# Issuing the store of each tile's values from ScalarE instead of GpSimd, in an eight-core streaming encoder layer

## The chip, the cores and the metric

The kernel runs on the 8 cores of one Trainium2 chip. Each core runs the same program on its own inputs; the cores do not talk to each other. A run's time is the device time of the slowest core, in microseconds (us). The profile is one execution, recorded by the hardware profiler on every core; where no core is named, a row is of the slowest one, core 4.

## The reference

The layer takes a prompt of 2,048 tokens behind 16 meta tokens, and a sample of 16 tokens for each core with a cache of 1,024 past tokens. Its first step, the one that matters here, is a normalisation and one projection:

```python
z = _rmsnorm(h, g) @ w_in
qa, ka, va, qi, ki, wi, qb, kb, vb = jnp.split(z, cuts, axis=-1)
ki = _layernorm(ki, kn_g, kn_b)
```

Then come an indexer that scores the keys with `qi`, `ki` and `wi`, a top-k selection of 256 keys for each query, sparse attention over `ka` and `va`, differential attention over `qb`, `kb` and `vb`, an output projection, an MLP with squared ReLU and a last normalisation. The new `ka`, `ki`, `va`, `vb` and `kb` of all tokens are outputs of their own, beside the hidden states. All is float32.

## The kernel before, in words

Each core projects all 2,080 rows (meta tokens, prompt, its sample) to keys and values, and attends only for its own 272 rows. The program is a sequence of stages, each a block in which every engine has its own list of instructions and engines wait on semaphores. The change is in the first stage, `project_values`, which lasts to about 262 us of the span. The later stages project keys (`project_keys`), attend for the sample and for the prompt, and end in the feed-forward part.

In `project_values` the rows go in 17 tiles of 128 (`TILES`; the first one taken, n = 0, is the last tile and has 32 rows). Each of the matrices is split into a high and a low float32r part, and a product is three matmuls. For tile n the work is:

- SyncE (SP) loads the tile transposed into `raw[i % 2]` (`load_item`, L432, tile name `vraw<-x_tiles`) once the low part of the tile two before has been made, and loads the same rows untransposed into one of three buffers `x_row` (`load_row`, L442).
- ScalarE (ACT) squares the row copy for the RMS (L683), makes the high part `hi` (`split`, L694), and VectorE (DVE) the low part `lo` (L792).
- TensorE (PE) computes the 704 columns `ka, ki, va, vb` in two halves of 352 (`tile_half`, L619), 24 matmuls each.
- VectorE scales the first half into `z[n % 2]` (L820), ScalarE the second (L708). Both first wait until the store of tile n-2, which read the same buffer, has landed (`s_zst`).
- VectorE goes on in its list with the low part of tile n+1, then the layer norm of `ki` in `z` (L827 to L840), then the operands for the transposes (L849, L851). GpSimd (POOL) computes the power -1/2 in that layer norm (L551).
- GpSimd issues the store of `z` to the output `values` (L554), 128 rows of 704 floats, after the layer norm (`s_ln`) and ScalarE's half (`s_take_act`).
- GpSimd also computes the inverse RMS of each row tile (L516 to L520) and stores it to `rinv` in memory (L524), 128 elements of 4 bytes for a tile, and sends query blocks to memory (`qS`, L529, and `qT`, L534).
- PE transposes the `ka` and `ki` columns of tile n-1 (L631), ScalarE copies them out (L700).

At tiles 2, 3, 11 and 12 there are index units besides: PE computes index scores (L653), ScalarE applies the ReLU (L724), VectorE adds them up (L864, L867). At other tiles VectorE and ScalarE halve intervals of the top-k threshold (L163, L185). The order of all this is written out by hand, engine by engine; ScalarE's list for a tile is square rows of n+1, high part of n+1, halvings, its half of z of n, transposes of n-1, ReLUs.

The profile counts two DMA queues that matter: q1, all transfers that SP issues ("hardware_dynamic"), and q0, all that GpSimd issues ("software_dynamic"). They share the core's 16 DMA engines.

Of the kernel before, what the change touches and what calls it, by code (L numbers as in the profile page):

```python
# [16 lines left out]
P = 128  # L17
# [13 lines left out]
OWN = 2 * P + DEC_SEQ  # L31
# [3 lines left out]
QBLK = (H_A + H_I + 2 * H_B) * DH // P  # L35
# [46 lines left out]
class Phase:  # L82
# [11 lines left out]
    def sem(self, name):  # L94
        self.sems.append(self.nc.alloc_semaphore(self.tag + name))
        return self.sems[-1]
# [134 lines left out]
def project_values(nc, x_tiles, x_groups, x, xqT, xq, w_values, w_queries, w_idx, gain, gain_sb, s_gain, q_scale, kn_gb, ident, cache_ki,  # L231
# [5 lines left out]
    ORDER = list(range(H_A // 2, (H_A + H_I) // 2)) + list(range(H_A // 2)) + list(range((H_A + H_I) // 2, QBLK))  # L237
# [3 lines left out]
    QBUF = 4  # L241
# [8 lines left out]
    with ExitStack() as ctx:  # L250
# [63 lines left out]
        s_qd = [sem(f"s_qd{i}") for i in range(2)]  # L314
        s_ql = sem("s_ql")
        s_qi = [sem(f"s_qi{i}") for i in range(2)]
        s_qs = [sem(f"s_qs{i}") for i in range(2)]
        s_kis = sem("s_kis")
        s_il, s_ir, s_ia = sem("s_il"), sem("s_ir"), sem("s_ia")
        LN = 5  # L320

        def at(n):

            return TILE_ORDER[n] * P

        def rows_of(n):
            return min(P, ROWS - at(n))
# [86 lines left out]
        def _(sp):  # L414
# [83 lines left out]
            sp.wait_ge(s_zst[0], 16 * ((TILES + 1) // 2))  # L498
            sp.wait_ge(s_zst[1], 16 * (TILES // 2))
            sp.wait_ge(s_rv, 16 * TILES)  # L500
            for i in range(2):
                sp.wait_ge(s_qs[i], 16 * (QBLK // 2))
                sp.wait_ge(*sent(QBLK - 2 + i))

        @block.gpsimd
        def _(pool):
            for i, value in enumerate((1.0 / D_MODEL, EPS, -0.5)):
                pool.memset(const[:, i:i + 1], value).then_inc(s_made, 1)
            pool.wait_ge(s_made, 3)

            def inverse_rms(r):

                rows = own_rows[r] if r < RT else rows_of(r - RT)
                v = rms[0:rows, r:r + 1]
                pool.wait_ge(s_ss, r + 1)
                pool.tensor_tensor(v, ss[0:rows, r:r + 1], const[0:rows, 0:1], ALU.mult).then_inc(s_eps, 1)  # L516
                pool.wait_ge(s_eps, 2 * r + 1)
                pool.tensor_tensor(v, v, const[0:rows, 1:2], ALU.add).then_inc(s_eps, 1)
                pool.wait_ge(s_eps, 2 * r + 2)
                pool.tensor_tensor(v, v, const[0:rows, 2:3], ALU.pow).then_inc(s_rms, 1)  # L520
                if r >= RT:
                    pool.wait_ge(s_rms, r + 1)
                    n = r - RT
                    pool.dma_start(rinv[at(n):at(n) + rows, :], v).then_inc(s_rv, 16)  # L524

            def send_queries(k):

                pool.wait_ge(*taken(query_use(k)))
                pool.dma_start(qS[ORDER[k]], QF[k % QBUF][:, 2 * P:OWN]).then_inc(s_qs[k % 2], 16)  # L529
                if QI_BLOCKS <= k < QBLK - 1:  # L530
                    pool.wait_ge(s_qlo, k + 1)
                    pool.wait_ge(s_qhi, k + 1)
                    for t in range(2):
                        pool.dma_start(qT[k - QI_BLOCKS, t], OUT[k % 2][:, :, t * P:(t + 1) * P].bitcast(F32))\  # L534
                            .then_inc(s_qd[k % 2], 16)

            for r in range(RT):
                inverse_rms(r)
            choice.constants(pool)
            for k in range(FIRST):  # L540
                if k == 2:
                    inverse_rms(RT)
                    inverse_rms(RT + 1)
                if k < FIRST - 1:
                    send_queries(k)
            for n in range(TILES):
                rows = rows_of(n)
                if 0 < n < TILES - 1:
                    inverse_rms(RT + n + 1)
                pool.wait_ge(s_var, n + 1)  # L550
                pool.tensor_tensor(st[0:rows, 3:4], st[0:rows, 2:3], const[0:rows, 2:3], ALU.pow).then_inc(s_istd, 1)  # L551
                pool.wait_ge(s_ln, n * LN + LN)
                pool.wait_ge(s_take_act, n + 1)
                pool.dma_start(z_out[at(n):at(n) + rows, :], z[n % 2][0:rows, :]).then_inc(s_zst[n % 2], 16)  # L554
                if n == 0:
                    send_queries(FIRST - 1)
            for k in range(FIRST, QBLK):
                send_queries(k)
# [120 lines left out]
        def _(act):  # L679
# [22 lines left out]
            def take_half(n):  # L702
                u, rows = tile_use(n, 1), rows_of(n)
                act.wait_ge(s_rms, RT + n + 1)
                if n >= 2:
                    act.wait_ge(s_zst[n % 2], 16 * (n // 2))
                act.wait_ge(s_acc, u + 1)
                act.activation(z[n % 2][0:rows, HALF_Z:ZCOLS], acc[u % 3][0:rows, 0:HALF_Z], ACT.Copy,  # L708
                               scale=rms[0:rows, RT + n:RT + n + 1]).then_inc(s_take_act, 1)

            def query_high(k):
                act.wait_ge(*taken(query_use(k)))
                if k >= 2:
                    act.wait_ge(*sent(k - 2))
                act.activation(OUT[k % 2][:, 0, :], QF[k % QBUF][:, :], ACT.Copy).then_inc(s_qhi, 1)
# [38 lines left out]
            for n in range(TILES):  # L754
                if 0 < n < TILES - 1:
                    square_rows(RT + n + 1)
                if n > 0:
                    split(tile_item(n) + 1)
                for h in stream_halving_after(n - 1):
                    choice.halve_on_scalar(act, stream, h)  # L760
                for h in near_halvings(n):
                    choice.halve_on_scalar(act, near, h)
                take_half(n)
                if n > 0:
                    take_transposes(n - 1)
                if n == 1:
                    act.wait_ge(s_tz, 2)
                    act.activation(KIS[:, PAST:SKEYS], KI[:, PKEYS:ROWS].bitcast(F32), ACT.Copy).then_inc(s_kis, 1)
                for u in tile_units.get(n, ()):
                    relu(u)  # L770
# [17 lines left out]
        def _(dve):  # L788
# [6 lines left out]
            def take_query(k):  # L795
                u = query_use(k)
                dve.wait_ge(s_acc, u + 1)
                if k == 0:
                    dve.wait_ge(s_rq, 1)
                    dve.tensor_copy(RBQ[:, :], LG[0][:, 0, 0:OWN]).then_inc(s_rb, 1)  # L800
                    dve.wait_ge(s_rb, 1)
                if k >= QBUF:
                    dve.wait_ge(s_qs[k % 2], 16 * ((k - QBUF) // 2 + 1))
                    dve.wait_ge(s_qlo, k - QBUF + 1)
                    dve.wait_ge(s_qhi, k - QBUF + 1)
                dve.scalar_tensor_tensor(QF[k % QBUF][:, :], acc[u % 3][:, 0:OWN], scale_sb[:, ORDER[k]:ORDER[k] + 1],
                                         RBQ[:, :], ALU.mult, ALU.mult).then_inc(s_take, 1)
# [1559 lines left out]
```

## Time and profile before

| | |
|---|---|
| median of 3 runs | 876.29 us (874.45 to 881.77) |
| the profiled execution | 864.73 us; span on its slowest core, core 4, 862.9 us |
| spans of the eight cores | 849.5 to 862.9 us, mean granted TensorE clock 0.923 to 0.934 |
| busy share on core 4 | PE 85%, DVE 60%, ACT 53%, POOL 16% |
| moved by DMA on core 4 | 112.03 MB, mean 130 GB/s |
| queues on core 4 | q1 45,184 packets, 103.42 MB; q0 2,848 packets, 7.79 MB |

How the rows further down are read. The table by stretches has the stretch and its length, then for PE, weight loads, DVE, ACT and POOL the busy time and number of instructions, then the TensorE clock granted (1.00 is full), the mean busy share of the 16 DMA engines (over 1 where packets overlap), and GB/s moved. A row of the DMA table names out<-in, the issuing engine, the number of transfers, the size of one and the median us from issue to landing. A row of waits says which engine and line waited for what: us in total, times, the longest. A row of the order of time has the start in us from the span's start, the duration, the engine and line, the operation, and in brackets how long the engine sat idle before it and what ended that.

### The profile page before, as it was taken

Reading aid. Unit: us, or ns where it says so; the run is one execution under the profiler, and the core shown is the slowest. Engines: PE = TensorE matmul, PEld = TensorE weight load, DVE = VectorE, ACT = ScalarE, POOL = GpSimd, SP = SyncE. Lnnn points to the kernel's source line nnn. Section 1 sums busy time; section 2 is a strip of 40 time slices with the busy share of each in tenths; the row PEclk is TensorE's granted clock in tenths of the full one; section 3 lists DMA queues with packets and bytes.
Section 4 is the critical chain, followed back from the end, with each engine's and each line's share of the span. In section 5 each row is a group of like instructions: output and inputs, shape, how many; then the busy total and the mean of one; then the engine's idle time right before and its main releaser. Section 6 shows DMA issues by size and latency. Waiting matters only on the chain. (4 is left out here: it accounts for less than half of the span.)

```text
span 862.9 us, 13116 instructions; the slowest of 8 cores (849.5 to 862.9 us)
## 1 busy us (share of the span) xinstructions
PE 729.3 (85%) x4848; PEld 685.9 (79%) x4848; DVE 514.9 (60%) x995; ACT 460.3 (53%) x837; POOL 135.7 (16%) x248
## 2 busy tenths in 40 slices
PE   4883868658578689997779999999789999999996
PEld 4672867658578588986338989999689999999995
DVE  3533555527448689966548794348466767744542
ACT  5431444235476666797744565656555555544440
POOL 1024212212113238573000010000100000000000
PEclk9996999888889889999888999999989999999998
DMA  8898999989964377742809230000084555555521
GB/s 259 263 128 144 113 107 147 149 104 103 69 96 153 99 206 151 196 123 90 236 3 275 55 74 1 26 2 1 3 288 158 173 174 180 179 174 173 172 96 52
DMA packets 48094, 112.03 MB, mean 130 GB/s; under 512 B 10896, under 2 KB 25408, under 8 KB 47392
## 3 DMA queue, kind: packets, MB, share of 16 engines
q1 hardware_dynamic: 45184, 103.42, 54.4%
q0 software_dynamic: 2848, 7.79, 3.3%
q8 instruction: 38, 0.62, 0.5%
q14 instruction: 24, 0.20, 0.2%
HBM read 96.65 MB, written 13.42 MB: 128 GB/s over the span
## 5 line engine op out<-in xcount | busy, mean ns | idle before, releaser
L619 PE MATMUL vacc<-vw_hi,vhi 128*128 128x352 f32 (+1 forms) x272 | 93.5, 344 | 31.2 <-DVE vlo L792 31.2
L619 PE MATMUL vacc<-vw_lo,vhi 128*128 128x352 f32 (+1 forms) x272 | 92.0, 338 | 0.0
L619 PE MATMUL vacc<-vw_hi,vlo 128*128 128x352 f32 (+1 forms) x272 | 91.5, 336 | 0.0
L619 PEld LDWEIGHTS vacc<-vw_hi,vhi 128*128 128x128 f32 (+1 forms) x272 | 53.8, 198 | 33.8 <-issue 31.7
L2016 PE MATMUL facc<-fa_hi,fw_hi 128*128 128x272 f32 x256 | 74.4, 290 | 0.0
L2016 PE MATMUL facc<-fU_hi,fw_hi 128*128 128x272 f32 x256 | 74.2, 290 | 0.0
L2016 PE MATMUL facc<-fa_hi,fw_lo 128*128 128x272 f32 x256 | 74.1, 289 | 0.0
L2016 PE MATMUL facc<-fU_hi,fw_lo 128*128 128x272 f32 x256 | 74.1, 289 | 0.0
L2016 PE MATMUL facc<-fU_lo,fw_hi 128*128 128x272 f32 x256 | 73.7, 288 | 0.0
L2016 PE MATMUL facc<-fa_lo,fw_hi 128*128 128x272 f32 x256 | 73.7, 288 | 0.0
L1122 PE MATMUL kacc<-kx_hi,kw_hi 128*128 128x416 f32 x160 | 59.8, 373 | 15.6 <-DVE kw_lo L1180 10.5
L2132 DVE TENSOR_TENSOR fw_lo<-fw_raw,fw_hi 128x1024 fp32r<-128x1024 f32 x42 | 51.4, 1224 | 36.0 <-ACT fw_hi L2088 36.0
L2088 ACT ACTIVATE fw_hi<-fw_raw 128x1024 fp32r<-128x1024 f32 x42 | 44.1, 1051 | 33.4 <-PE facc L2016 27.3
L1713 PE MATMUL pPV<-pV,OT 128*128 128x64 f32 (+2 forms) x464 | 60.3, 273 | 0.3 <-ACT OT L1791 0.3
L1791 ACT ACTIVATE OT<-pTP 128x512 f32<-128x512 f32 (+1 forms) x64 | 33.8, 555 | 49.4 <-PE pTP L1698 49.1
L1713 PEld LDWEIGHTS pPV<-pV,OT 128*128 128x128 f32 (+1 forms) x464 | 57.4, 191 | 1.8 <-issue 0.8
L1122 PE MATMUL kacc<-kx_hi,kw_lo 128*128 128x416 f32 x160 | 58.7, 367 | 0.0
L1122 PE MATMUL kacc<-kx_lo,kw_hi 128*128 128x416 f32 x160 | 58.2, 364 | 0.0
L619 PEld LDWEIGHTS vacc<-vw_lo,vhi 128*128 128x128 f32 (+1 forms) x272 | 53.8, 198 | 0.8
L619 PEld LDWEIGHTS vacc<-vw_hi,vlo 128*128 128x128 f32 (+1 forms) x272 | 53.6, 197 | 0.8
L1775 ACT ACTIVATE pX<-pX,pmx 128x1040 f32<-128x1040 f32 (+1 forms) x32 | 50.8, 1588 | 6.3 <-DVE pmx L1833 6.3
L694 ACT ACTIVATE vhi<-vraw 128x1024 fp32r<-128x1024 f32 (+1 forms) x24 | 24.7, 1028 | 52.8 <-DMA vraw<-x_tiles 46.8
(285 smaller groups left out, 1952.0 us busy)
## 6 DMA issues: line engine op xcount, KB each, us to landing
fw_raw<-w_blocks SPq DMA_DIRECT2D x42, 512.0 KB, 3.6
S_all<-w_blocks SPq DMA_DIRECT2D x30, 512.0 KB, 3.5
vraw<-x_tiles SPq DMA_DIRECT2D x17, 512.0 KB, 16.2
DTn<-x_groups SPq DMA_DIRECT2D x40, 208.0 KB, 4.0
vx_row<-x SPq DMA_DIRECT2D x16, 512.0 KB, 22.1
values<-vz POOLq DMA_DIRECT2D x16, 352.0 KB, 18.7
keys<-late SPq DMA_DIRECT2D x20, 208.0 KB, 3.2
pV<-values SPq DMA_DIRECT2D x4, 1024.0 KB, 13.7
```

What stands on the lines that cost most here:

```text
L619: mm = pe.matmul(acc[u % 3][0:rows, 0:HALF_Z], xs[i % 2][:, c, 0:rows], ws[:, c, cols], start=(c == 0 and j == 0), stop=(c == DC - 1 and j ...
L694: act.activation(hi[i % 2][:, :, 0:rows], raw_of(i)[:, :, 0:rows], ACT.Copy).then_inc(s_hi, 1)
L1122: mm = pe.matmul(acc[s % 4][:, 0:TG], ws[:, b, c, :], xs[i % XR][:, :], start=(c == 0 and j == 0), stop=(c == DC - 1 and j == 2))
L1713: mm = pe.matmul(pv[:, 0:size], PTr[n % 3][0:rows, j - 4 * k, :], V[0:rows, j, a:a + size], start=(j == 0), stop=(j == nb[t] - 1))
L1775: act.activation(X[g % XB][:, 0:n_of[t]], X[g % XB][:, 0:n_of[t]], ACT.Exp, bias=mx[:, g % 4, k:k + 1], scale=-1.0, accum_out=sm[:, g % 4: ...
L1791: act.activation(PTr[n % 3][0:rows, 0:size, :], TP[bank_use[("p", n)] % 2][0:rows, 0:size, :], ACT.Copy).then_inc(s_pt, 1)
L2016: mm = pe.matmul(acc[u % ACC][:, 0:T], w[s % WR][:, c, :], a, start=first and i == 0, stop=last and i == 2)
L2088: act.activation(w_hi[s % WR][:, :, :], w_raw[s % RAW], ACT.Copy).then_inc(s_whi, 1)
L2132: dve.tensor_tensor(w_lo[s % WR][:, :, :], w_raw[s % RAW], w_hi[s % WR][:, :, :].bitcast(F32), ALU.subtract).then_inc(s_wlo, 1)
```

## The change

ScalarE issues the store, right after its own half of z and ahead of the transposes; the instruction is gone from GpSimd's list, whose two waits ahead of it stay and now hold its next instruction. The query transfers, still on GpSimd, get four semaphores in place of two.

```diff
-        s_qs = [sem(f"s_qs{i}") for i in range(2)]
+        s_qs = [sem(f"s_qs{i}") for i in range(QBUF)]
...
                 pool.wait_ge(s_ln, n * LN + LN)
                 pool.wait_ge(s_take_act, n + 1)
-                pool.dma_start(z_out[at(n):at(n) + rows, :], z[n % 2][0:rows, :]).then_inc(s_zst[n % 2], 16)
                 if n == 0:
                     send_queries(FIRST - 1)
...
+            def store_values(n):
+
+                rows = rows_of(n)
+                act.wait_ge(s_ln, n * LN + LN)
+                act.wait_ge(s_take_act, n + 1)
+                act.dma_start(z_out[at(n):at(n) + rows, :], z[n % 2][0:rows, :]).then_inc(s_zst[n % 2], 16)
...
                 take_half(n)
+                store_values(n)
                 if n > 0:
                     take_transposes(n - 1)
...
                 if k >= QBUF:
-                    dve.wait_ge(s_qs[k % 2], 16 * ((k - QBUF) // 2 + 1))
+                    dve.wait_ge(s_qs[k % QBUF], 16 * (k // QBUF))
```

ScalarE's list at tile 2 before: half of z, transposes (`KA`, `vKI`), ReLUs (`vR`) of the index units, then the rows and the high part of the next tile.

```order
L708 ACTIVATE vz<-vacc,vrms 128x352 [waits vs_acc,values_sent0,vs_rms]
L700 ACTIVATE KA<-vtps 128x128 [waits vs_tr]
L700 ACTIVATE vKI<-vtps 128x128
L724 ACTIVATE vR<-vLG 16x2x260 [waits vs_il] x2
L724 ACTIVATE vR<-vLG 16x2x260 [waits vs_ia,vs_il] x2
L683 ACTIVATE vx_row,vss<-vx_row 128x1024 [waits vs_row1]
```

The same place after the change.

```order
L708 ACTIVATE vz<-vacc,vrms 128x352 [waits vs_acc,values_sent0,vs_rms]
L716 DMA values<-vz 128x704 [waits vs_take_act,vs_ln]
L700 ACTIVATE KA<-vtps 128x128 [waits vs_tr]
L700 ACTIVATE vKI<-vtps 128x128
L731 ACTIVATE vR<-vLG 16x2x260 [waits vs_il] x2
L731 ACTIVATE vR<-vLG 16x2x260 [waits vs_ia,vs_il] x2
L683 ACTIVATE vx_row,vss<-vx_row 128x1024 [waits vs_row1]
```

The store, with its wait for VectorE's layer norm (`vs_ln`), now stands ahead of the transposes, the ReLUs and the next tile's work.

GpSimd's list at tile 1 before: power of the layer norm (`vst`), store, and the inverse RMS with its own store (`rinv`).

```order
L524 DMA rinv<-vrms 128x1 [waits vs_rms]
L551 TENSOR_TENSOR vst<-vst,vconst 128x1 [waits vs_var]
L554 DMA values<-vz 128x704 [waits vs_take_act,vs_ln]
L516 TENSOR_TENSOR vrms<-vss,vconst 128x1 [waits vs_ss]
L518 TENSOR_TENSOR vrms<-vrms,vconst 128x1 [waits vs_eps]
```

The same place after the change.

```order
L525 DMA rinv<-vrms 128x1 [waits vs_rms]
L552 TENSOR_TENSOR vst<-vst,vconst 128x1 [waits vs_var]
L517 TENSOR_TENSOR vrms<-vss,vconst 128x1 [waits vs_ss,vs_take_act,vs_ln]
L519 TENSOR_TENSOR vrms<-vrms,vconst 128x1 [waits vs_eps]
L521 TENSOR_TENSOR vrms<-vrms,vconst 128x1 [waits vs_eps]
```

GpSimd keeps the waits and loses one instruction a tile; between two stores of `rinv` nothing else stands in its queue any more.

## Rows read from the trace of the kernel before

**Rows 1.** Table by stretches, core 4; columns as told above.

```profile
20.00:40.00 20.00, 18.10 (x120) 14.63 (x121) 11.23 (x18) 8.08 (x11) 1.31 (x2) 0.91 1.00 297
44.00:262.00 218.00, 154.44 (x886) 149.18 (x887) 108.67 (x291) 87.26 (x181) 48.88 (x105) 0.85 0.95 119
60.00:68.00 8.00, 2.12 (x14) 1.82 (x12) 0.00 (x0) 0.03 (x1) 0.00 (x0) 0.80 1.02 21
232.00:252.00 20.00, 16.55 (x91) 16.35 (x92) 11.46 (x31) 18.64 (x39) 3.81 (x8) 0.83 0.80 62
262.00:300.00 38.00, 27.62 (x182) 25.54 (x181) 27.20 (x40) 26.23 (x52) 10.70 (x17) 0.90 0.36 102
```

**Rows 2.** DMA table of the stretch from 60 to 330 us.

```profile
vraw<-x_tiles SPq DMA_DIRECT2D x12, 512.0 KB, 16.5
values<-vz POOLq DMA_DIRECT2D x16, 352.0 KB, 18.7
...
rinv<-vrms POOLq DMA_DIRECT2D x15, 0.5 KB, 18.3
```

**Rows 3.** DMA table of the stretch from 262 to 300 us.

```profile
qT<-vOUT POOLq DMA_DIRECT2D x10, 128.0 KB, 2.6
```

**Rows 4.** DMA issues of the whole span, from the page.

```profile
keys<-late SPq DMA_DIRECT2D x20, 208.0 KB, 3.2
```

**Rows 5.** Waits in the stretch from 44 to 262 us.

```profile
POOL vst L551 <- DVE vst L833: 106.8, 14, 16.7
DVE vz L820 <- DMA values<-vz: 64.6, 11, 13.0
ACT vhi L694 <- DMA vraw<-x_tiles: 45.9, 10, 11.5
...
PE vacc L619 <- DVE vlo L792: 31.2, 8, 8.8
...
PE vLG L653 <- ACT vR L724: 15.0, 3, 11.0
```

**Rows 6.** The store's line: durations in ns, first and last start.

```profile
L554 POOL DMA_DIRECT2D values<-vz x17: 549/584/812, 68.3 to 259.8; - x17
```

**Rows 7.** Order of time on POOL: the first store, and tiles 3 and 4.

```profile
68.34 0.55 POOL L554 DMA_DIRECT2D values<-vz  x1 [19.15 <-issue]
...
97.46 0.58 POOL L554 DMA_DIRECT2D values<-vz  x1 [0.88 <-DVE vz L840]
...
102.29 0.58 POOL L524 DMA_DIRECT2D rinv<-vrms  x1 [0.30 <-POOL vrms L520]
...
106.31 0.58 POOL L554 DMA_DIRECT2D values<-vz  x1 [0.93 <-DVE vz L840]
```

**Rows 8.** Order of time on DVE: tile 3, and the halves of tiles 6, 8, 9.

```profile
93.34 0.58 DVE L820 TENSOR_SCALAR vz<-vacc,vrms 128x352 f32<-128x352 f32 x1 [9.10 <-DMA values<-vz]
...
96.94 0.23 DVE L840 TENSOR_TENSOR vz<-vln,vkn 128x64 f32<-128x64 f32 x1
...
126.94 0.58 DVE L820 TENSOR_SCALAR vz<-vacc,vrms 128x352 f32<-128x352 f32 x1 [6.81 <-DMA values<-vz]
...
149.40 0.58 DVE L820 TENSOR_SCALAR vz<-vacc,vrms 128x352 f32<-128x352 f32 x1 [2.61 <-DMA values<-vz]
...
163.96 0.58 DVE L820 TENSOR_SCALAR vz<-vacc,vrms 128x352 f32<-128x352 f32 x1 [6.79 <-DMA values<-vz]
```

**Rows 9.** Order of time on ACT: tile 3, two late loads, tile 16.

```profile
93.33 0.55 ACT L708 ACTIVATE vz<-vacc,vrms 128x352 f32<-128x352 f32 x1 [5.78 <-DMA values<-vz]
...
173.24 1.06 ACT L694 ACTIVATE vhi<-vraw 128x1024 fp32r<-128x1024 f32 x1 [7.36 <-DMA vraw<-x_tiles]
...
232.26 1.06 ACT L694 ACTIVATE vhi<-vraw 128x1024 fp32r<-128x1024 f32 x1 [11.45 <-DMA vraw<-x_tiles]
...
255.70 0.55 ACT L708 ACTIVATE vz<-vacc,vrms 128x352 f32<-128x352 f32 x1 [4.24 <-DMA values<-vz]
```

**Rows 10.** Order of time on SP: the issue of a load.

```profile
100.83 0.33 SPq L442 DMA_DIRECT2D vx_row<-x  x1
```

More of the change, by code:

```diff
@@ L500, in _ @@
             sp.wait_ge(s_rv, 16 * TILES)
+            for i in range(QBUF):
+                sp.wait_ge(s_qs[i], 16 * -(-(QBLK - i) // QBUF))
             for i in range(2):
-                sp.wait_ge(s_qs[i], 16 * (QBLK // 2))
                 sp.wait_ge(*sent(QBLK - 2 + i))
@@ L528, in send_queries @@
                 pool.wait_ge(*taken(query_use(k)))
-                pool.dma_start(qS[ORDER[k]], QF[k % QBUF][:, 2 * P:OWN]).then_inc(s_qs[k % 2], 16)
+                pool.dma_start(qS[ORDER[k]], QF[k % QBUF][:, 2 * P:OWN]).then_inc(s_qs[k % QBUF], 16)
                 if QI_BLOCKS <= k < QBLK - 1:
```

## The prediction

> **What bounds the kernel now.** I began with the table by stretches. The changed stage runs from about 44 to 262 us; there PE is busy 154.44 of 218 us, so the matmuls do not fill it, while the 16 DMA engines are busy at a share of 0.95 and move only 119 GB/s [rows 1]. The same engines moved 297 GB/s at a share of 1.00 between 20 and 40 us [rows 1]. The reader is to see a stage in which the DMA engines are full with transfers that go slowly: 297 / 119 = 2.5 times slower than they can.
>
> Why slowly? Between 60 and 68 us the share is 1.02 and the rate 21 GB/s [rows 1], and no store of values is on its way: the first is issued at 68.34 us [rows 7]. So the stall does not come from that store. Behind the stage, from 262 to 300 us, GpSimd's queue still carries queries, and those land after 2.6 us at a DMA share of 0.36 [rows 1, 3]. What stops there is the store of `rinv`, 512 bytes in 4-byte elements that take 18.3 us to land [rows 2]. I take it as the likely cause of the slow engines; the change leaves it where it is.
>
> Next the DMA table and the waits. The store of values lands after 18.7 us, a tile's load after 16.5 [rows 2]. VectorE waits 64.6 us in all for the store of two tiles before, ScalarE 45.9 us for loads of the next tile, and PE 31.2 us for the low parts that hang on both [rows 5]. So two chains run side by side, and which ends last changes from tile to tile. A tile takes (259.8 - 68.3) / 16 = 12.0 us [rows 6].
>
> **The change, part by part.**
>
> *GpSimd* loses 17 issues of 0.584 us (median), 9.9 us of its time [rows 6]. It waits 106.8 us for VectorE in the power of the layer norm [rows 5], and the two waits that stood ahead of the store stay. I cost this at a gain of nothing: that idle time hides it. Were it gone, 0.6 us a tile would count.
>
> *The store's landing.* Before, the store of tile 4, issued at 106.31, was still awaited at 126.94 [rows 7, 8], 20 us, and in GpSimd's queue it stood behind the `rinv` store of 102.29. After, it has ScalarE's queue to itself but the same 16 DMA engines. No row shows a transfer that ScalarE issues. From below, the nearest is the 208 KB store that SP issues, 3.2 us [rows 4], which by size makes 3.2 x 352 / 208 = 5.4 us, in a later stage with no `rinv` store; from above 18.7 us, unchanged; below 5.4 is excluded, since that row has freer engines. I take 11.3 us, 16.5 x 352 / 512, from the loads of this very stage [rows 2], because they meet the same slow engines.
>
> *What follows for the loop.* z has two buffers, so the store's chain takes landing plus about 3.8 us (from VectorE's half at 93.34 to the end of the layer norm at 96.94 + 0.23 [rows 8]) for two tiles: (18.7 + 3.8) / 2 = 11.3 us a tile before, near the 12.0 seen, and (11.3 + 3.8) / 2 = 7.6 after. The load's chain has two buffers as well: 16.5, the high part's 1.06 [rows 9] and about as much for the low part make (16.5 + 2.1) / 2 = 9.3 us a tile. By latency alone a tile would go from 12.0 to 9.3, and 14 tiles would give 38 us.
>
> *Why I do not take that.* The loop cannot run faster than the DMA engines serve it, and they are busy 0.95 of the stage. If each tile's transfers take the engines as long as now, at most 0.05 x 218 = 10.9 us can be squeezed out [rows 1]. The idle part is where latency has left holes, for instance a share of 0.80 from 232 to 252 us [rows 1]. Removing one of two chains closes most of the holes, not all, since the loads' chain still makes some: two of its late landings cost 7.36 and 11.45 us [rows 9]. I take 8 us, bounds 0 and 10.9.
>
> The Trainium skill has a rule against the change here: its page "DMA: Bandwidth & Descriptors", section "Issuing engines are not separate DMA queues", says that transfers end on the same 16 engines whoever starts them, and that another issuing engine saves only the sequencer's time. By it alone the gain would be nothing and the sum 876.
>
> *ScalarE* gains 17 issues, and a wait. SP's issue of a load takes 0.33 us [rows 10]; I take that for ScalarE too, bounds 0.33 and GpSimd's 0.58 [rows 6]: 17 x 0.33 = 5.6 us of ScalarE's time. The wait is for the layer norm: in tile 3 ScalarE's half ends at 93.33 + 0.55 = 93.88 and the layer norm at 97.17 [rows 8, 9], so 3.3 us. Behind it stand the transposes, ReLUs, the squares and the next high part. If this held in all 17 tiles, ScalarE would lose 17 x 3.6 = 62 us. Most of it lies beside something: it waits 45.9 us for loads a few instructions later [rows 5], and where the store is no longer late VectorE starts its half before ScalarE can, so that the layer norm is nearly done. On the path it counts where ScalarE is full, 18.64 of 20 us from 232 to 252 [rows 1]. Two stores fall into those 20 us; I take 1 us for each, a third of the 3.6, bounds 0 and rival C below.
>
> *The semaphores* of the queries change names and counts only, and the same transfers are waited for: nothing.
>
> **Sum:** -8 + 2 = -6 us. The profiled execution took 864.73 us, 1.3% under the median of the runs shown, so I carry the difference over: 864.73 would become 858.7, and 876.29 becomes **870 us**.
>
> **The rivals.**
>
> *The store's wait was real time (B).* In five places a late store was not followed by a load that was later still: 9.10, 6.81, 2.61 and 6.79 us on VectorE and 4.24 on ScalarE [rows 8, 9], 29.6 us together. If the engines' full share is only a queue of waiting transfers that runs faster once the stores no longer stand behind `rinv`, these go, less a microsecond each before the accumulators are there: 25 us, **851**. For it: 20 us of landing for 352 KB, and the place behind `rinv` in the queue. Against it: the share of 0.95, and the stall at 60 us without any store of values. The Trainium skill, "DMA: Bandwidth & Descriptors", section "Queues, rings and completion order", has each engine go round its queue rows packet by packet, which would let a store in ScalarE's row pass the `rinv` packets; no row here shows two such rows yet.
>
> *ScalarE becomes the late one (C).* The new wait stands ahead of the ReLUs of tiles 2, 3, 11 and 12, where PE already waits 15.0 us for them [rows 5]. If the layer norm keeps 3.3 us behind and the engines give nothing back, four tiles pay 3.6 us each, 14 us, and **890** comes out. It decides as soon as VectorE's layer norm ends later than PE's wait for the ReLU begins. For it: that row of PE's. Against it: in those tiles the layer norm was late because the store was.
>
> *The change does not reach its aim (D).* The store sits in stalled engines as long as before and nothing moves: **876**. That is what the rule on issuing engines, named above, amounts to.
>
> **How the numbers follow.** My forecast (A) has 0.48, B 0.27, C 0.15, D 0.10. A measurement of this kernel tells about 1% from no change, 8.8 us, so faster means below 867.5 and slower above 885. A's own range is 863 to 876, and 0.07 of its 0.48 lies under 867.5. Faster is B and that, 0.34; slower is C, 0.15; the same is the rest, 0.51. For 8 in 10 the range takes in A and D, B but for its lowest third, down to 848, and half of C, up to 886, which leaves out 0.17.
>
> **What would show it.** Right, if in the changed profile the store lands in 8 to 14 us, VectorE's wait for it falls below 20 us, the share of the DMA engines in the stage stays at 0.95 or more, the `rinv` store still takes over 12 us, and ScalarE's wait for tile loads grows. For B, the loads too would land in less than 14 us and the stage would end 20 us earlier. For C, PE's wait for ReLUs would pass 25 us, and ScalarE would show idle time ahead of line 700 that the layer norm ends. For D, the store still takes 18 us. The forecast is wrong at its root if the DMA engines turn out slow for a reason that the place of the store decides, for then the 10.9 us are no bound.

## The result: 1.2% slower, and the profile after

The changed kernel took 882.90 us (median of 20 runs, 875.20 to 935.65), the kernel before 876.68 us beside it on the same chip (20 runs, 863.36 to 926.10). The ratio is **1.012, 95% interval 1.007 to 1.017**; it is taken over the undisturbed runs alone, so it is not the quotient of the two medians. The forecast was 870 us and most likely no difference that can be told; what came is a small loss. The profiled execution took 876.28 us, on core 4 a span of 874.5.

First the table by stretches of the changed kernel, core 4, to be read against [rows 1].

```profile
44.00:262.00 218.00, 156.55 (x854) 151.17 (x855) 105.04 (x279) 87.93 (x179) 39.84 (x89) 0.84 0.97 110
60.00:68.00 8.00, 4.41 (x29) 4.16 (x27) 0.00 (x0) 0.00 (x0) 1.47 (x4) 0.98 1.02 32
262.00:300.00 38.00, 29.81 (x196) 28.84 (x195) 26.57 (x40) 22.34 (x43) 8.85 (x14) 0.91 0.49 121
```

On core 4 the DMA engines are as full as before (0.97 for 0.95) and slower still: 110 GB/s for 119 in the same 218 us. The stall at 60 us is there again, and behind 262 us the share falls as it did (0.49, before 0.36). Not every core is slower: over the eight cores the mean rate in this stretch is 116.5 GB/s for 123, but cores 6 and 7 moved 127 and ended after 851.6 and 840.4 us.

Where the time goes shows at the first of the keys matmuls, which follow the stage. On core 4 they start at 297.0 us before and at 309.0 us after the change. That is 12.0 us later, and the span grew by 11.6 us: the whole loss comes ahead of the keys matmuls. Before:

```profile
L1122 PE MATMUL kacc<-kx_hi,kw_hi x160: 344/352/687, 297.0 to 403.8; 128*128 128x416 f32 x160
```

After:

```profile
L1130 PE MATMUL kacc<-kx_hi,kw_hi x160: 348/352/687, 309.0 to 416.1; 128*128 128x416 f32 x160
```

The mean of this start over the eight cores goes from 293.5 to 298.2 us. This mean is used again below, as a mark of where the stage ends.

The DMA table from 60 to 330 us, against [rows 2]:

```profile
q10 hardware_dynamic: 2351, 5.86, 8.6%
...
vraw<-x_tiles SPq DMA_DIRECT2D x12, 512.0 KB, 18.3
...
values<-vz ACTq DMA_DIRECT2D x15, 352.0 KB, 19.6
...
rinv<-vrms POOLq DMA_DIRECT2D x14, 0.5 KB, 20.1
```

The store now has a queue of its own, q10, and lands no sooner: 19.6 us for 18.7. The tile loads, which the change does not touch, land after 18.3 us for 16.5, the 512 bytes of `rinv` after 20.1 for 18.3. On core 4 these three take 5 to 11% longer to land. Over the cores that is not clear: the median landing of the store lies between 15.9 and 18.7 us before and between 15.5 and 20.2 after, that of the loads between 12.2 and 20.7 us, and then between 12.2 and 23.8.

The waits from 44 to 262 us (in all, times, longest), against [rows 5]:

```profile
POOL vst L552 <- DVE vst L841: 111.1, 14, 18.0
DVE vz L828 <- DMA values<-vz: 64.4, 11, 18.5
ACT vhi L694 <- DMA vraw<-x_tiles: 57.3, 9, 11.4
PE vacc L619 <- DVE vlo L800: 36.0, 9, 6.8
ACT KA L700 <- DVE vz L848: 34.1, 13, 4.1
...
ACT vz L708 <- DMA values<-vz: 13.9, 4, 4.6
...
PE vLG L653 <- ACT vR L731: 13.4, 4, 7.3
```

VectorE's wait for the store is what it was (64.4 for 64.6 us). ScalarE's wait for loads grew from 45.9 to 57.3 us, PE's for the low parts from 31.2 to 36.0. New is ScalarE's wait at line 700: that is the wait for the layer norm in front of the store, 34.1 us in 13 tiles, 2.6 us each. It stands in place of another: ahead of its half of z, ScalarE waits for the same store as VectorE, and that wait fell from 44.2 to 13.9 us. Before:

```profile
ACT vz L708 <- DMA values<-vz: 44.2, 7, 16.8
```

PE's wait for the ReLUs did not grow (13.4 for 15.0).

The order of time on ScalarE at tiles 3 and 4 shows what stands behind that wait:

```profile
100.95 0.34 ACTq L716 DMA_DIRECT2D values<-vz  x1
101.33 0.28 ACT L700 ACTIVATE KA<-vtps 128x128 fp32r<-128x128 f32 x1 [3.34 <-DVE vz L848]
...
112.35 1.06 ACT L694 ACTIVATE vhi<-vraw 128x1024 fp32r<-128x1024 f32 x1 [6.47 <-DMA vraw<-x_tiles]
113.31 0.54 ACT L708 ACTIVATE vz<-vacc,vrms 128x352 f32<-128x352 f32 x1
117.01 0.34 ACTq L716 DMA_DIRECT2D values<-vz  x1
117.39 0.28 ACT L700 ACTIVATE KA<-vtps 128x128 fp32r<-128x128 f32 x1 [3.55 <-DVE vz L848]
```

An issue takes 0.34 us. The wait ahead of it is 3.3 to 3.6 us, and after it ScalarE still waits 6.47 us for a load: the load, not ScalarE, is what the next tile lacks.

### The profile page after: what moved, and what is told of

It reads as the page before. It is cut to its first block and busy times, and to the rows that moved or that the text cites. A ratio compares the mean times of both kernels' runs of the same rounds, so it can differ in the third digit from the quotient of the medians.

```text
span 874.5 us, 13134 instructions; the slowest of 8 cores (840.4 to 874.5 us)
## 1 busy us (share of the span) xinstructions
PE 740.1 (85%) x4848; PEld 695.4 (80%) x4848; DVE 514.8 (59%) x995; ACT 461.2 (53%) x837; POOL 126.0 (14%) x231
## 3 DMA queue, kind: packets, MB, share of 16 engines
q10 hardware_dynamic: 2352, 5.86, 2.7%
## 5 line engine op out<-in xcount | busy, mean ns | idle before, releaser
L619 PE MATMUL vacc<-vw_hi,vhi 128*128 128x352 f32 (+1 forms) x272 | 96.9, 356 | 36.5 <-DVE vlo L800 36.0
L619 PE MATMUL vacc<-vw_lo,vhi 128*128 128x352 f32 (+1 forms) x272 | 95.1, 350 | 0.0
L619 PE MATMUL vacc<-vw_hi,vlo 128*128 128x352 f32 (+1 forms) x272 | 94.7, 348 | 0.0
L619 PEld LDWEIGHTS vacc<-vw_hi,vhi 128*128 128x128 f32 (+1 forms) x272 | 56.5, 208 | 39.7 <-issue 37.9
L1721 PEld LDWEIGHTS pPV<-pV,OT 128*128 128x128 f32 (+1 forms) x464 | 57.3, 191 | 1.8 <-issue 0.8
L828 DVE TENSOR_SCALAR vz<-vacc,vrms 128x352 f32<-128x352 f32 (+1 forms) x17 | 9.9, 583 | 81.0 <-DMA values<-vz 72.7
L619 PEld LDWEIGHTS vacc<-vw_lo,vhi 128*128 128x128 f32 (+1 forms) x272 | 56.6, 208 | 0.8
L619 PEld LDWEIGHTS vacc<-vw_hi,vlo 128*128 128x128 f32 (+1 forms) x272 | 56.2, 206 | 0.8
```

Of the source, the lines that this page charges most:

```text
L619: mm = pe.matmul(acc[u % 3][0:rows, 0:HALF_Z], xs[i % 2][:, c, 0:rows], ws[:, c, cols], start=(c == 0 and j == 0), stop=(c == DC - 1 and j ...
L828: dve.tensor_scalar(z[n % 2][0:rows, 0:HALF_Z], acc[u % 3][0:rows, 0:HALF_Z], rms[0:rows, RT + n:RT + n + 1], None, ALU.mult).then_inc(s_t ...
L1721: mm = pe.matmul(pv[:, 0:size], PTr[n % 3][0:rows, j - 4 * k, :], V[0:rows, j, a:a + size], start=(j == 0), stop=(j == nb[t] - 1))
```

## The experiments

Three questions: what makes the DMA engines slow; what in the change costs the 1.2%; and what the change is worth when the engines are not slow. All ratios are to the kernel before, run beside them; chips differ, and on two of them the kernel before took 903 and 904 us.

### What makes the engines slow

**The inverse norms stored once.** GpSimd's store of `rinv` in each tile goes; at the end TensorE turns the 17 columns into rows, ScalarE copies them, and one store sends 16 rows of 512 bytes (a second one, left out here, the 32 values of the short tile).

```diff
-                    pool.dma_start(rinv[at(n):at(n) + rows, :], v).then_inc(s_rv, 16)
...
+                    pe.transpose(rps[0:TILES - 1, 0:P], rms[:, RT + 1:RT + TILES], idn[:, :])
...
+                    pool.dma_start(rinv[0:(TILES - 1) * P, :].rearrange("(n p) o -> n (p o)", p=P), rrow[:, 0:P])\
```

> The kernel before, but the inverse norms (rinv) no longer leave tile by tile as 128 elements of 4 bytes: after the last tile TensorE turns their columns into rows, ScalarE copies them, and GpSimd stores them once, in rows of 512 bytes. Theory 1 (the many 4-byte elements hold up the DMA engines of the whole values stage, so nothing about the values store could help there): the stretch from 44 us to the start of the keys matmuls, 293 us on the mean of the cores before, becomes shorter by 30 to 60 us, because TensorE is busy only 154 of the 218 us between 44 and 262 us; the tile loads land in under 8 us instead of 16.5, the values store in under 8 us instead of 18.7; the kernel takes 815 to 850 us. Rival (the engines are full of payload, 119 GB/s each, or the values store itself holds them up): the loads still land 12 us or more after their issue and the kernel stays within 1.5 per cent of the one before (865 to 890 us).

Measured: 804.71 us against 902.86, ratio 0.894 (0.886 to 0.902). On another chip later:

> The kernel before with the single store of the inverse norms, once more: 0.88 to 0.90 of the kernel before.

Measured: 796.05 us against 882.87, ratio **0.8975 (0.894 to 0.901)**. Its stretch table and its DMA table from 60 to 330 us:

```profile
44.00:262.00 218.00, 202.72 (x1248) 195.67 (x1249) 170.95 (x393) 140.44 (x299) 70.62 (x124) 0.97 0.56 171
```

```profile
vraw<-x_tiles SPq DMA_DIRECT2D x12, 512.0 KB, 3.6
values<-vz POOLq DMA_DIRECT2D x15, 352.0 KB, 3.4
...
rinv<-vrrow POOLq DMA_DIRECT2D x1, 8.0 KB, 2.0
```

With 8 KB of data stored in another shape, loads land in 3.6 us instead of 16.5 and the values in 3.4 instead of 18.7. PE is now busy 202.72 of the same 218 us (the last part of them already in the next stage, which begins earlier), and the DMA engines only 0.56. The keys matmuls start at 218.4 us in the mean of the cores, for 293.5. The theory that the `rinv` stores hold the engines up stands; that the engines were full of payload (119 GB/s is what all 16 move together) falls.

**Which property of those stores.** Each of the next four starts from the single store and puts a store that nobody reads into each tile, at the old place. What differs is the shape of the tensor `probe`, and in the last run also what is stored.

```diff
+                    pool.dma_start(probe[at(n):at(n) + rows, 0:1], v).then_inc(s_rv, 16)
```

Side by side, `probe` of (2080, 1), the control:

> The kernel before with the single store of the inverse norms at the end, and at the old place of each tile's store one of the same 128 elements of 4 bytes, side by side, into a tensor that nobody reads. If side by side is what hurts, the whole gain goes: 0.98 to 1.02 of the kernel before, with tile loads landing after 15 us or more. If something else of the old store hurt (its place between GpSimd's waits, its tensor), the gain stays: 0.87 to 0.90.

Measured: ratio **0.999 (0.992 to 1.006)**. The whole gain is gone again.

64 bytes apart, `probe` of (2080, 16), the same 128 elements of 4 bytes:

> As the run before, with the elements 64 bytes apart (the tile's 128 elements in 8 KB). If only elements that share a piece of 64 bytes or less hold each other up: 0.87 to 0.90 of the kernel before. If it is that they share 512 bytes: between 0.90 and 1.02, nearer to the upper end the more of the eight neighbours matter.

Measured: ratio **0.905 (0.894 to 0.916)**.

512 bytes apart, `probe` of (2080, 128):

> The kernel before with the single store of the inverse norms at the end, and besides, at the place where each tile's inverse norms were stored, a store of the same 128 elements of 4 bytes into a tensor of its own that nobody reads, 512 bytes apart from each other. If a write of 4 bytes as such holds up the engines: the whole gain goes, 0.97 to 1.02 of the kernel before. If they hurt one another because all 128 lie in the same 512 bytes: the gain stays, 0.88 to 0.91 of the kernel before.

Measured: ratio 0.877 (0.871 to 0.884).

128 elements of 64 bytes, taken from the identity matrix:

> As the run before, but the store that nobody reads is of 128 elements of 64 bytes, one behind the other (8 KB). If the number of elements per tile is what hurts: 0.97 to 1.02 of the kernel before. If it is their 4 bytes: the gain stays, 0.88 to 0.91.

Measured: ratio 0.878 (0.873 to 0.884). These two ran on the chip where the kernel before took 904 us; in time the three are level, 792.27, 793.38 and 793.90 us.

GpSimd's queue on the pages of the control and of the one 64 bytes apart:

```profile
q0 software_dynamic: 2912, 7.79, 4.2%
```

```profile
q0 software_dynamic: 2912, 7.79, 2.8%
```

The packets and bytes are the same; only the time that the packets took is not. The DMA rows of the two from 60 to 330 us:

```profile
values<-vz POOLq DMA_DIRECT2D x16, 352.0 KB, 18.5
```

```profile
vraw<-x_tiles SPq DMA_DIRECT2D x12, 512.0 KB, 4.4
values<-vz POOLq DMA_DIRECT2D x16, 352.0 KB, 3.2
...
probe<-vrms POOLq DMA_DIRECT2D x15, 0.5 KB, 2.5
```

The same elements from the same column, by the same engine, at the same place, in as many packets: side by side they make the values land after 18.5 us, 64 bytes apart after 3.2. So neither their number, nor their 4 bytes, nor the wait for them hurts, but that they lie side by side in memory. Whether it is the 16 elements that share 64 bytes or the 128 that share 512 was not separated, and why neighbours hold each other up was not measured. The Trainium skill, page "DMA: Bandwidth & Descriptors", section "Why small descriptors are slow (HBM only)", puts the price of small transfers into fixed overheads for each packet and descriptor. Here that is not what counts: 128 such elements in every tile, 64 bytes apart, left the gain where it was.

**Latency or throughput.** Three buffers for z instead of two, in the kernel before and in the changed one.

```diff
-        z = [sb(f"z{i}", [P, ZCOLS]) for i in range(2)]
+        z = [sb(f"z{i}", [P, ZCOLS]) for i in range(3)]
```

> The kernel before with three buffers for a tile's values instead of two, so that tile n's copies wait for the store of tile n - 3 and not of n - 2; the 4-byte elements stay. Theory latency (each tile waits for the landing of a store two tiles back, and the 4-byte elements matter only because they make that landing 18.7 us): VectorE's wait for the store, 64.6 us between 44 and 275 us, falls under 25 us, and the kernel gains 2 to 5 per cent. Theory throughput (the 4-byte elements take the DMA engines for a fixed time per tile, whatever waits for what): within 1 per cent of the kernel before, the waits for the store turn into waits for the tile loads.

Measured: 909.05 us against 904.24, without an interval; no gain. Its waits from 44 to 262 us and its DMA rows from 60 to 330:

```profile
ACT vhi L694 <- DMA vraw<-x_tiles: 132.9, 10, 31.8
...
DVE vz L820 <- DMA values<-vz: 18.7, 2, 9.4
```

```profile
vraw<-x_tiles SPq DMA_DIRECT2D x12, 512.0 KB, 31.0
values<-vz POOLq DMA_DIRECT2D x16, 352.0 KB, 27.6
```

VectorE's wait for the store falls from 64.6 to 18.7 us, as it should, ScalarE's own wait for it (44.2 us before) is gone, and both come back as ScalarE's wait for loads, 132.9 us for 45.9: 154.7 us of waiting before, 151.6 here. These rows are of the slowest core, and the two traces are of different chips. But no core of either falls out of line: VectorE waits at most 18.7 us for the store, where it was 56.2 to 64.8, and ScalarE 75.4 to 132.9 us for loads, where it was 18.8 to 60.4. With more transfers under way the values land after 18.1 to 27.6 us on the eight cores (15.9 to 18.7 before). So the stage seems to go as fast as the held-up engines let it, whichever buffer is freed early; a wait for a store in such a stage is then a queue, not a latency that can be bought off.

> The changed kernel with three buffers for a tile's values. If the changed kernel loses because its store lands later and the tiles wait for it (theory latency), the third buffer takes that away: within 0.7 per cent of the kernel before with three buffers. If the loss lies in what the two queues do to the DMA engines together (theory throughput), it stays 1 to 2.5 per cent above the kernel before with three buffers.

Measured: ratio 1.012 (1.006 to 1.018) to the kernel before with two buffers, as large as the loss of the changed kernel. To the kernel before with three buffers it is 913.64 / 909.05, 0.5%, but without an interval for that one. So this run does not tell the two theories apart; the one before it does.

### What in the change costs

**ScalarE's wait alone.** The kernel before, with the wait put into ScalarE's list and no issue behind it.

```diff
                 take_half(n)
+                act.wait_ge(s_ln, n * LN + LN)
```

> The kernel before, with GpSimd issuing the store as it did, and with ScalarE's wait for the layer norm alone, where the change puts it, with no issue behind it. Theory A (the wait is what costs): 0.8 to 1.5 per cent slower than before, 882 to 890 us. Theory B (the loss is in the queues): within 0.4 per cent, 872 to 880 us.

Measured: ratio 1.0008 (0.992 to 1.009). The waits from 44 to 262 us have the new row, as large as in the changed kernel:

```profile
ACT KA L700 <- DVE vz L841: 34.3, 10, 16.0
...
ACT vz L708 <- DMA values<-vz: 5.3, 1, 5.3
```

34 us of waiting cost nothing that shows: ScalarE would have waited for the store at its next half of z, where 5.3 us are left of 44.2. The interval reaches to 0.9%, so this run alone does not exclude a part of the loss.

**The store later.** The changed kernel, with the issue of tile n moved into the next turn, behind the squares, where the layer norm is long done.

```diff
-                store_values(n)
...
                     square_rows(RT + n + 1)
                 if n > 0:
+                    store_values(n - 1)
                     split(tile_item(n) + 1)
```

> The changed kernel, with the issue of tile n's store moved on ScalarE from right behind the half of its values to the next turn of the loop, behind the squares of a row and ahead of the next split; the layer norm is then long done and ScalarE waits for nothing at the issue. Theory A (the 1.2 per cent is ScalarE's wait for the layer norm, which holds up the copies of the transposes, the squares, the row loads and the inverse norms): the loss goes, 868 to 880 us, at most 0.4 per cent above the kernel before. Theory B (the loss is in the DMA queues: twice as many packets of half the size, or the inverse norms that go out earlier): it stays at 0.9 to 2 per cent above the kernel before, 884 to 894 us, since the store is issued 3 to 10 us later and takes the same packets.

Measured: ratio **1.0375 (1.028 to 1.047)**, worse than either theory had it. VectorE's wait for the store from 44 to 262 us:

```profile
DVE vz L829 <- DMA values<-vz: 104.8, 9, 23.6
```

Without the wait for the layer norm the loss is larger than the changed kernel's own. That does not clear the wait by itself, as this run also issues each store later, and the tiles wait longer for it (104.8 us for 64.4, on another chip). It shows that taking the wait away in this manner wins nothing. (Here too values and elements lie in two queues.)

**The packets.** The queues on the page of the changed kernel:

```profile
q10 hardware_dynamic: 2352, 5.86, 2.7%
q0 software_dynamic: 1536, 1.93, 0.9%
```

ScalarE's queue carries the 5.86 MB of the values in 2,352 packets. GpSimd's had 2,848 packets and 7.79 MB before, so it carried the same 5.86 MB in 1,312. To give the kernel before the smaller packets, its store was split into even and odd rows.

```diff
+                for a in range(2):
+                    pool.dma_start(z_out[at(n) + a:at(n) + rows:2, :], z[n % 2][a:rows:2, :]).then_inc(s_zst[n % 2], 16)
```

> The kernel before, whose store of a tile's values GpSimd issues in two halves, even rows and odd rows, so that its packets are of one row (2816 bytes) as in the changed kernel, and not of two (5632 bytes). Theory packets (twice as many packets of half the size cost the 1.2 per cent, as each packet queues behind stalled ones): 0.7 to 2 per cent slower than before. Theory order (what costs is that the values and the 4-byte elements now lie in two queues and are in flight together): within 0.5 per cent, plus at most 0.3 for 17 more issues on GpSimd.

Measured: ratio 1.013 (1.005 to 1.021). It looks like the theory of the packets, but the premise did not hold. The page's queue row of that kernel:

```profile
q0 software_dynamic: 3136, 7.79, 4.2%
```

3,136 packets are 288 more than before, where rows in packets of their own would have added some 1,040. What this run measured is a second issue and a second completion for each tile, not the size of packets; its loss is not explained here. In the mean of the cores the keys matmuls start at 303.1 us in this run, and at 302.5 in the control with the elements side by side, on the same chip: nothing of it shows there.

**Which queue holds what.** If the values and the 4-byte elements of a tile hurt each other when they lie in two queues, there are four arrangements to compare. Both on ScalarE, one behind the other:

```diff
                 act.dma_start(z_out[at(n):at(n) + rows, :], z[n % 2][0:rows, :]).then_inc(s_zst[n % 2], 16)
+                act.dma_start(rinv[at(n):at(n) + rows, :], rms[0:rows, RT + n:RT + n + 1]).then_inc(s_rv, 16)
```

> The changed kernel, in which ScalarE also issues the store of the tile's inverse norms, right behind its values in the same queue; GpSimd issues neither. Theory order: the values are ahead of their tile's 4-byte elements and no longer fight with them, so the loss goes: within 0.5 per cent of the kernel before or up to 2 per cent faster, and the values land sooner than the 19.6 us of the changed kernel. Theory packets: 0.7 to 2 per cent slower than before still. Theory ScalarE's wait: the same 0.7 to 2 per cent.

> The changed kernel with values and inverse norms of a tile both issued by ScalarE, one behind the other in one queue, once more, for an interval. Theory two queues (the loss is there because values and 4-byte elements lie in different queues): 0.98 to 1.003 of the kernel before. Theory packets or ScalarE's wait: 1.007 to 1.025.

The values on GpSimd as before, the elements on ScalarE:

```diff
                 take_half(n)
+                act.dma_start(rinv[at(n):at(n) + rows_of(n), :], rms[0:rows_of(n), RT + n:RT + n + 1]).then_inc(s_rv, 16)
```

> The kernel before, in which ScalarE issues the store of the inverse norms behind its half of the tile, and GpSimd keeps the store of the values: the two lie in two queues again, the other way round, and the values keep their packets of two rows. Theory order: 0.7 to 3 per cent slower than before, with the values landing later than 19 us. Theory packets or ScalarE's wait: within 0.5 per cent.

The changed kernel itself, beside these:

> The changed kernel unchanged, as the measure for the other runs of this chip: 0.5 to 1.8 per cent slower than the kernel before, as it was on the chip where it was first timed (1.2).

Measured, as ratios to the kernel before:

| | elements from GpSimd | elements from ScalarE |
|---|---|---|
| values from GpSimd | 1 | **1.033** (1.024 to 1.042) |
| values from ScalarE | **1.012** (1.007 to 1.017), again 1.027 (1.016 to 1.037) | **0.999** (0.993 to 1.005) |

(Both on ScalarE: 875.73 us against 881.47 in the first comparison, without an interval; the ratio in the table is of the second, 885.87 against 882.87.)

The same move, values from GpSimd to ScalarE, costs 1 to 3% where GpSimd keeps the elements and gives 3% back where ScalarE has them. What counts is not the issuer but whether the two lie in one queue. The end of the stage follows the table. On one chip the keys matmuls start, in the mean of the eight cores, at 302.5 us with both on GpSimd (the control with the elements side by side), at 312.1 in the changed kernel, at 313.7 with the elements on ScalarE alone, and at 299.2 with both on ScalarE.

The landings of the tile loads do not carry the table. From 60 to 330 us, on the slowest cores, with values on GpSimd and elements on ScalarE:

```profile
vraw<-x_tiles SPq DMA_DIRECT2D x12, 512.0 KB, 21.4
```

With both on ScalarE, in the second run and in the first:

```profile
vraw<-x_tiles SPq DMA_DIRECT2D x12, 512.0 KB, 16.7
```

```profile
vraw<-x_tiles SPq DMA_DIRECT2D x12, 512.0 KB, 19.7
```

Before it was 16.5 us; changed, 18.3. The first run with both on ScalarE lies above the changed kernel, at no loss of time. The values do not follow either: with both on ScalarE they land after 20.8 us and no time is lost.

With both on ScalarE the packets are of one row, as in the changed kernel, and ScalarE waits for the layer norm. As no time is lost there, neither of these two suspects costs 1% by itself. One difference stayed: there the elements also go out later, behind their tile's values. So the changed kernel with GpSimd's issue moved to that moment, the queues left apart:

```diff
                 pool.wait_ge(s_ln, n * LN + LN)
                 pool.wait_ge(s_take_act, n + 1)
+                pool.dma_start(rinv[at(n):at(n) + rows, :], rms[0:rows, RT + n:RT + n + 1]).then_inc(s_rv, 16)
```

> The changed kernel, in which GpSimd goes on issuing the inverse norms, but at the moment at which ScalarE issues the tile's values, behind the same two waits. Two queues as in the changed kernel, time of issue as with both on ScalarE. Theory two queues: 1.007 to 1.035 of the kernel before. Theory time of issue (what heals it is that the elements go out behind their tile's values, whichever the queue): 0.98 to 1.003.

Measured: ratio **1.014 (1.007 to 1.020)**. The loss stays (the keys matmuls start at 312.5 us, and at 297.3 with both on ScalarE on the same chip), so it is not the moment. What is left is the queue, together with the packets that an issuer makes of the elements.

Why two queues are worse was not measured. In one queue the elements of a tile can only be reached behind its values or behind those of the tile before; in two, both are open to the engines at once. That this is the way is argued, not shown. ScalarE also sends the elements in more packets (q10 has 4,704 in place of 2,352 when it does), so the second column of the table is not the first with the queue alone changed.

### What the change is worth without the slow engines

The changed kernel with the single store:

> The changed kernel with the same single store of the inverse norms. If the new issuer costs time through what it does to the stalled DMA engines, the change is worth nothing or a little once they no longer stall: within 0.5 per cent of the kernel before with the single store, 815 to 850 us. If it costs time through ScalarE, which now waits for the layer norm in every tile (14 waits of some 2 to 4 us on the slowest core), the loss of some 10 us stays or grows, as TensorE then waits for ScalarE's parts alone: 6 to 20 us above the kernel before with the single store.

Measured: 794.10 us against 902.86, ratio 0.8815 (0.876 to 0.887).

> The changed kernel with the single store, once more. If ScalarE's wait for the layer norm is on the path of the stage once loads and stores land in 4 us: 0.2 to 0.8 per cent slower than the kernel before with the single store (the keys matmuls began 2.6 us later in the first runs). If the first medians were right, 0.5 to 1.5 per cent faster.

Measured: 796.31 us against 882.87, ratio **0.8985 (0.895 to 0.902)**, where the kernel before with the single store has 0.8975 (0.894 to 0.901). The 1.4% that seemed to lie between the two in the first runs did not come back. Its waits from 44 to 262 us:

```profile
ACT KA L711 <- DVE vz L863: 5.4, 6, 1.4
```

ScalarE's wait for the layer norm shrinks to 5.4 us, and in the time nothing is left of the change in either direction. The traces show a little: in the mean of the cores the keys matmuls start at 220.5 us for 218.4, and in the first pair at 221.9 for 219.3. Some 2 us, 0.3%, is within the interval. The Trainium skill's rule in the prediction (page "DMA: Bandwidth & Descriptors", section "Issuing engines are not separate DMA queues") is borne out here, and only here: with the engines held up, the choice of issuer moved the time by 1 to 3%.

Both kernels with the single store beat the kernel before and the changed one by a tenth. Which engine issues the values then makes no difference in time that these runs can tell.

## Why the prediction missed, step by step

- **The bound: right.** The engines are full in the stage because of the `rinv` stores, and the change leaves those. Taking them away gave 10%, side by side again took it all back.
- **GpSimd's issues at nothing: right in size.** Its wait for VectorE is still 111.1 us. But the freed issues changed the front of the stage, which the prediction did not follow: GpSimd no longer stood 19.15 us at its first store [rows 7], and the next two `rinv` stores went out at 56.00 and 61.34 us, ahead of where its first store of values had stood. The stall from 60 to 68 us is there as before, and the run that issues the elements later, with the values, has the loss too, so it does not come from this.

```profile
56.00 0.60 POOL L525 DMA_DIRECT2D rinv<-vrms  x1 [0.29 <-POOL vrms L521]
...
61.34 0.58 POOL L525 DMA_DIRECT2D rinv<-vrms  x1 [0.29 <-POOL vrms L521]
```

- **The store's landing: the step that failed.** Taken at 11.3 us, "from the loads of this very stage", it came out at 19.6. The 18.7 us before were read as a place behind `rinv` in a queue that the store would leave. It left the queue, and the engines held it just as long. Scaling the loads' 16.5 us by bytes had no ground in these engines: [rows 2] had 0.5 KB land after 18.3 us and 512 KB after 16.5. The upper bound, 18.7, was no bound either: the prediction took the engines' slowness as given, and it depends on how the stores are arranged.
- **The loop, -8 us: wrong in sign, as it hung on that step.** A shorter landing would not have saved it either: with the third buffer VectorE's wait for the store fell under the 20 us that the prediction asked for, and no time was won. The cap by the engines' idle share, 10.9 us, bounds a gain from filling holes. It says nothing of a loss by making the full part slower, and that is what came: the stage ended 12.0 us later on core 4, with 110 GB/s for 119 at a share of 0.97. (The rate alone does not price it: the control with the elements side by side moved 109 GB/s at 1.00 on its slowest core and lost nothing.) The prediction's last sentence names this case, an engine that is slow "for a reason that the place of the store decides", but gave it no chance and no price.
- **ScalarE, +2 us: not shown wrong.** The issue is 0.34 us as taken, the wait 2.6 us a tile where 3.3 to 3.6 was read. Its cost on the path is within the interval of the run with the wait alone, 0.8% down to 0.9% up, and with the single store the stage ends 2.1 and 2.6 us later, near the 2 taken. That they agree is in part luck, as the 1 us for each of two stores was an estimate for other waits. The prediction passed over one row: ScalarE already waited 44.2 us for the same store, and the new wait took that one's place.
- **The semaphores at nothing:** they are part of the changed kernel with the single store, which is level with its partner.
- **The rivals.** B, the store's wait as real time, falls with the third buffer, which took most of that wait away at no gain. C has the sign that came, and its idle time ahead of line 700 (34.1 us), but not its mechanism: PE's wait for the ReLUs is 13.4 us, under the 25 it asked for, and ScalarE's wait alone costs nothing that shows. D had the landing right (19.6 us, "as long as before") and the time at 876, without the extra loss. No rival had the two queues making each other slower.

## What to carry to other kernels

When DMA engines show a full share and a low rate, look for a store of tiny neighbouring elements before moving transfers between engines: its own bytes are nothing, but here it cost 10% of the kernel, and turning a column into rows on TensorE first, or spreading the elements 64 bytes apart, removes it. In a stage held up in this way a wait for a transfer is a queue; here another buffer and another issuer moved the wait and gained nothing. And a transfer that shares a queue with the one that holds up the engines may be better off there than in a queue of its own, so price a move between queues with a loss too.

## What the runs showed that was not expected

- 128 elements of 4 bytes in a tile, side by side, made the other transfers of the stage land some five times later (16.5 us for 3.6, 18.7 for 3.4); 64 bytes apart they cost nothing that can be measured.
- The engines' busy share was 0.93 to 1.00 in every held-up stage. A share near one therefore does not say that bytes move: 119 GB/s at 0.95 before, 171 GB/s at 0.56 with the single store, but 297 GB/s at 1.00 ahead of the stage.
- The interaction of queues: 1.033 and 1.012 to 1.027 apart, 0.999 together on the other engine.
- GpSimd sends two rows of 2,816 bytes as one packet, ScalarE one row, and splitting GpSimd's store into even and odd rows did not change that.
- With a third buffer the store landed after 18.1 to 27.6 us on the eight cores, for 15.9 to 18.7, and the waits moved from the store to the loads, at no gain.
- In one execution of one kernel the cores' medians of a landing can differ by 1.7 times (loads before, 12.2 to 20.7 us). A change of a tenth on one core is no finding by itself.
